# Row statistics of a diffusion backbone layer from token-major copies of x, projection in three PSUM banks, and a new order on VectorE

## The chip, the cores and the metric

The kernel runs on the eight cores of one Trainium2 chip, the same program on each, with other tokens. Its time is the device time of the slowest core in microseconds. A core has five engines that run side by side and meet by semaphores: TensorE (PE, matrix products into PSUM), VectorE (DVE), ScalarE (ACT), GpSimd (POOL) and SyncE (SP, which here only issues DMAs). Each engine takes its instructions in the order in which they are written.

## The reference

One layer is computed for 128 context tokens and 1024 latent tokens of 1024 channels. What matters here is its beginning:

```
sh1, sc1, g1, ... = split(silu(cvec) @ w_ada + b_ada)       # adaLN, six parts
h    = x * rsqrt(mean(x * x) + eps) * norm_mix * (1 + sc1) + sh1
proj = h @ w_in                                             # 512 pool columns, 512 state columns
pool = pooling mixer of proj[:, :512] over windows 2, 4, 8, 16
ssm  = bidirectional state-space mixer of proj[:, 512:]
x    = x + g1 * (concat(pool, ssm) @ w_out)
x    = x + g2 * mlp(adaLN(rmsnorm(x)))
```

The root mean square of a token is a factor of its whole row, so a projection of the unnormalised x, scaled by channel, can be multiplied by it afterwards.

## The kernel before, in words

Every core projects all 1152 tokens onto the 512 state columns, in nine tiles of 128 tokens: tiles 0 to 7 are latent, tile 8 is the context. x comes with channels on partitions (XR, three buffers). For tile t GpSimd multiplies x by the channel scales (scaled, L606), ScalarE rounds it to z_hi and keeps the neighbour tokens that the pooling mixer needs (tile_hi, L731), VectorE subtracts to get z_lo (tile_lo, L1106), and TensorE makes three products for each of eight channel blocks (project, L1397): high by high, high by low, low by high. The result of tile t lies in PSUM bank 4 or 5. VectorE multiplies it by the reciprocal root of the tile's tokens, adds the projected shift and writes the row (project_out, L1110). Projection t waits for row t-2, as it uses the same bank again.

The roots are made from x as well. ScalarE squares the tile (squares, L719), VectorE adds up the eight channel blocks in one reduction (square_sum, L1090), TensorE sums over partitions by a product with ones (sums, L1375), into bank 3, once by token on partitions and once spread over all partitions for the neighbour tokens, ScalarE takes the root (root, L725) and VectorE the reciprocal (recip, L1097). GpSimd scales x in place, so it first waits for the square.

Other work is woven into the loop over tiles. TensorE turns 16 pieces of a table of the state-space mixer inside projections 2 to 5 (turn_tables, L1425), ScalarE copies each (turned, L758), and TensorE waits for the copy of two pieces before; at tiles 2 and 4 it computes a half of an adaLN part (ada_half, L1442), and inside projection 8 it turns the first chunks of the rows (turn_chunks, L1414). VectorE makes its parts of the tables (table, L1072), three operations each, in the order that the list TABLES (L62) gives per tile; GpSimd makes the others (table_im, L595). In VectorE's loop (L1166) a tile's turn is: the reduction of tile t+2, z_lo of tile t+2, the tables, then row t. Before the loop stand three reductions, the first adaLN additions (mods_out, L984) and the first tables.

SyncE issues every large DMA from one list (L534 to L574): weight units of 1 MB into a ring of four buffers, each behind the wait for the unit that it replaces, and the tiles of x, each behind z_lo and the neighbour copy of the tile three before. After projection 8 TensorE computes the pooling mixer's products (L1486) with turns of chunks between them, which ScalarE copies (chunks_out, L802). Then come the mixer's states, folds and scans, the output projection and the MLP, which the change leaves as they are.

The functions that the change touches follow.

## Time and profile before

| | |
|---|---|
| runs shown | 418.53 and 420.76 us, median 419.64 |
| profiled execution | 412.69 us, span of its slowest core 410.9 us |
| spans of the eight cores | 405.8 to 410.9 us |
| mean granted TensorE clock of the cores | 0.920 to 0.949 of full speed |
| PE busy | 330.2 us (80% of the span), 3252 instructions |
| PEld busy (weight loads, beside PE) | 294.6 us (72%) |
| DVE busy | 310.6 us (76%), 576 instructions |
| ACT busy | 186.8 us (45%), 315 instructions |
| POOL busy | 147.6 us (36%), 190 instructions |
| DMA | 78.74 MB, mean 192 GB/s |
| chain that ended last | PE 46%, DVE 25%, POOL 15%, ACT 5%, DMA 2% |

The profile is of one execution, on the slowest of its cores. Times in it are microseconds from the start of the span unless marked ns. Busy shares are means over stages that have different limits, so they say little by themselves; the chain that ended last is followed back from the last instruction, at each step to what released it. A row of a timeline has the start, the duration, the engine, the line of the kernel, the operation with the names and shapes that it writes and reads, and in brackets how long the engine had been idle before it and what ended that. The granted clock is 1.00 where TensorE had its upper level (2.4 GHz) throughout and 0.50 where it had the lower (1.2 GHz).

### The profile page before, as it was taken

The page shows a single profiled execution, that of the slowest core. Times are in us where ns is not written, and L with a number is a line of the kernel's source. Part 1 is how long each engine was busy: PE and PEld are TensorE (multiplying, and loading weights), DVE is VectorE, ACT ScalarE, POOL GpSimd, SP SyncE. Part 2 cuts the span into 40 slices and gives each one's busy share as a digit, 9 for nine tenths or more (in the row PEclk, how much of TensorE's full clock was granted, in tenths as well). Part 3 has the DMA queues.
Part 4 walks back from the last instruction along what each step waited for, and adds up shares of the span by engine and source line. Part 5 has one row for each costly group of instructions (what it writes and reads, how often), then busy time and mean ns, then how long its engine had stood idle before and what let it go on. Part 6 is the DMA issues. An engine that isn't in the chain of part 4 may idle for free.

```text
span 410.9 us, 8093 instructions; the slowest of 8 cores (405.8 to 410.9 us)
## 1 busy us (share of the span) xinstructions
PE 330.2 (80%) x3252; PEld 294.6 (72%) x3252; DVE 310.6 (76%) x576; ACT 186.8 (45%) x315; POOL 147.6 (36%) x190
## 2 busy tenths in 40 slices
PE   1244967988987997997545889669999998999992
PEld 1133752876875796986433789569999998999992
DVE  5849854999998497896996649917989886766824
ACT  4025314545510814686214757416566574546421
POOL 0009357799797421999988000000000000000000
PEclk9999978999998999998668899889999999999998
DMA  7999478161500205707889743697878788687201
GB/s 204 299 339 350 156 220 293 52 257 51 207 2 0 35 18 204 234 3 90 254 197 345 250 161 120 244 302 260 275 256 283 248 276 299 210 277 244 91 2 57
DMA packets 21445, 78.74 MB, mean 192 GB/s; under 512 B 6816, under 2 KB 11040, under 8 KB 13088
## 3 DMA queue, kind: packets, MB, share of 16 engines
q1 hardware_dynamic: 20656, 78.08, 58.3%
q8 instruction: 26, 0.43, 0.4%
q10 hardware_dynamic: 752, 0.15, 0.2%
q14 instruction: 11, 0.09, 0.1%
HBM read 75.23 MB, written 0.62 MB: 185 GB/s over the span
## 4 chain that ended last, share of the span: by engine, by line
PE 46%; DVE 25%; POOL 15%; issue 6%; ACT 5%; DMA 2%; DVEq 0%; ACTq 0%; POOLq 0%
PE psum L1621 22%; PE psum L1622 8%; PE psum L1498 3%; DVE square_sum L1095 3%; PE psum L1364 3%; POOL states L406 2%; POOL states L409 2%; DVE w_lo L1123 2%; DVE psum L1078 2%; POOL fold_g L400 2%; POOL fold_g L401 2%; DVE z_lo L1108 2%; DMA raw<-stream 2%; DVE to_state_t L1080 2%; DVE to_state_t L1079 2%
## 5 line engine op out<-in xcount | busy, mean ns | idle before, releaser
L1123 DVE TENSOR_TENSOR w_lo<-raw,w_hi 128x2048 fp32r<-128x2048 f32 x36 | 82.5, 2291 | 27.1 <-ACT w_hi L756 27.1
L756 ACT ACTIVATE w_hi<-raw 128x2048 fp32r<-128x2048 f32 x36 | 68.7, 1911 | 24.2 <-PE psum L1622 20.5
L1621 PE MATMUL psum<-hidden,w_hi 128*128 128x288 f32 x256 | 63.5, 342 | 1.4 <-DVE hidden L1311 1.4
L1621 PE MATMUL psum<-h_mlp,w_hi 128*128 128x288 f32 x256 | 64.4, 346 | 0.0
L1622 PE MATMUL psum<-h_mlp,w_lo 128*128 128x144 f32 x256 | 59.2, 231 | 0.0
L1364 PE MATMUL psum<-raw,cond 128*32 128x128 f32 x768 | 35.4, 357 | 29.3 <-DVE mods L988 15.6
L1622 PE MATMUL psum<-hidden,w_lo 128*128 128x144 f32 x256 | 58.8, 230 | 0.0
L1364 PEld LDWEIGHTS psum<-raw,cond 128*32 128x32 f32 x768 | 29.6, 145 | 32.7 <-issue 26.4
L1622 PEld LDWEIGHTS psum<-h_mlp,w_lo 128*128 128x128 f32 x256 | 49.8, 194 | 0.0
L1621 PEld LDWEIGHTS psum<-hidden,w_hi 128*128 128x128 f32 x256 | 48.2, 188 | 1.6 <-DVE hidden L1311 1.6
L1621 PEld LDWEIGHTS psum<-h_mlp,w_hi 128*128 128x128 f32 x256 | 48.9, 191 | 0.4 <-issue 0.4
L1622 PEld LDWEIGHTS psum<-hidden,w_lo 128*128 128x128 f32 x256 | 49.1, 192 | 0.0
L1393 PE MATMUL psum<-w_in_hi,z_hi 128*128 128x512 f32 x72 | 32.2, 447 | 13.0 <-DVE proj L1117 7.1
L610 POOL TENSOR_TENSOR x<-x,scale 128x1024 f32<-128x1024 f32 x9 | 19.2, 2134 | 45.2 <-DVE scale L1131 29.5
L895 ACT ACTIVATE lo_sum<-psum 128x288 f32<-128x288 f32 x26 | 10.7, 411 | 48.0 <-PE psum L1622 48.0
L1394 PE MATMUL psum<-w_in_lo,z_hi 128*128 128x512 f32 x72 | 29.8, 414 | 0.0
L1395 PE MATMUL psum<-w_in_hi,z_lo 128*128 128x512 f32 x72 | 29.5, 410 | 0.0
L1260 DVE TENSOR_TENSOR gemm_sum<-lo_sum,psum 128x288 f32<-128x288 f32 x26 | 11.8, 453 | 20.5 <-ACT lo_sum L895 19.7
L1393 PEld LDWEIGHTS psum<-w_in_hi,z_hi 128*128 128x128 f32 x72 | 14.5, 201 | 15.7 <-issue 7.5
L717 ACT ACTIVATE ada_row<-psum 128x128 f32<-128x128 f32 x12 | 3.3, 276 | 46.0 <-PE psum L1364 45.9
L1557 PE MATMUL psum<-u_chunks,to_state 128*128 128x155 f32 x128 | 19.7, 302 | 2.8 <-DVE states L1227 2.2
L1557 PEld LDWEIGHTS psum<-u_chunks,to_state 128*128 128x128 f32 x128 | 17.3, 189 | 4.9 <-issue 3.3
(298 smaller groups left out, 725.4 us busy)
## 6 DMA issues: line engine op xcount, KB each, us to landing
raw<-stream SPq DMA_DIRECT2D x63, 1024.0 KB, 6.5
x<-x_tiles SPq DMA_DIRECT2D x9, 512.0 KB, 9.9
raw_in<-w_in_ssm SPq DMA_DIRECT2D x2, 1024.0 KB, 21.2
local<-kernels SPq DMA_DIRECT2D x8, 128.0 KB, 5.1
local<-kernels SPq DMA_DIRECT2D x16, 64.0 KB, 5.3
x_own_sb<-x_own SPq DMA_DIRECT2D x1, 576.0 KB, 8.2
y_out<-h_mlp_full SPq DMA_DIRECT2D x2, 288.0 KB, 2.3
b_raw<-b_in SPq DMA_DIRECT2D x1, 512.0 KB, 24.1
```

The costliest lines, as they stand in the source:

```text
L610: GP.tensor_tensor(x, x, SCL[0][:, :, cond_of(t):cond_of(t) + 1].to_broadcast([P, KB, P]), ALU.mult).then_inc(s.z, 1)
L756: S.activation(split_bufs(w)[0], raw_of(w)[:], ACT.Copy).then_inc(s.w_hi, 1)
L1095: V.tensor_reduce(SS[t % 2][:], SQ[:].rearrange("p k t -> p t k"), mybir.AxisListType.X, ALU.add).then_inc(s.sq_sum, 1)
L1123: tt(lo[:, c], raw_of(w)[:, c], hi[:, c].bitcast(F32), ALU.subtract).then_inc(s.w_lo_v, 1)
L1364: last = mm(ada_rows(h)[32 * t:32 * t + 32, :], CV[:, 4 * kh + k, :], RAW[n % RING][:, k * 512 + t * P:k * 512 + (t + 1) * P], start=(kh = ...
L1393: mm(out, sh, mh, start=first, stop=False)
L1394: mm(out, sh, ml, start=False, stop=False)
L1395: return mm(out, sl, mh, start=False, stop=last)
L1498: last = mm(PS[:, POOL_BANKS[i], 0:b - a], raw[k // 4][:, o:o + P], ZP[:, k].rearrange("p m j r -> p (m j r)")[:, a:b], start=(k == 0), st ...
L1557: last = mm(PS[:, state_bank(n), c * (ULAT + UROW):(c + 1) * (ULAT + UROW)], WT[:, g, c, :], UF[:, g, UPAD:], start=(c == 0), stop=True, s ...
L1621: mm(o[:, 0:HL], hi[:, c], rows[:, k, :], start=(first and k == k0), stop=(last and k == k1 - 1), skip_group_check=True)
L1622: ins = mm(o[:, 0:OWN], lo[:, c], rows[:, k, 0:OWN], start=False, stop=(last and k == k1 - 1), skip_group_check=True)
```

## The change

The host passes the tokens of x a second time, x_rows, with tokens on partitions and the 1024 channels in a row. SyncE loads these tiles into two buffers XT, tile t+2 behind the square of tile t. ScalarE squares a tile in place with an accumulator output, so that a token's sum of squares lands on its partition (SSC), and takes the root at once; VectorE's reductions, its two sum buffers, the buffer of squares and TensorE's sums per tile are gone. GpSimd scales x when x has landed. The spread sums of neighbour tokens are made once, behind projection 8: GpSimd multiplies the identity by the sums (SSD), between two of its last tables, and TensorE multiplies by ones (near_sums); two roots of ScalarE follow, now in front of the chunk copies.

Bank 3 is thereby free, and the projections go round banks 3, 4 and 5: projection t waits for row t-3. In VectorE's loop row t now stands first (from tile 1 on), then z_lo of tile t+2, then the tables, which are dealt out anew; z_lo and a table of tile 2 move in front of the loop. In ScalarE's loop the square and root of tile t+1 stand at the head of turn t, ahead of the copies of turned tables; its first part has root 0 between z_hi of tile 2 and adaLN half 3. Some small buffers move.

```diff
-TABLES = (((0, 2),), ((0, 3), (0, 4)), ((0, 5), (0, 6), (1, 6)), ((0, 7), (1, 7)), ((2, 0), (2, 1)), ((2, 2), (2, 3)),
-          ((2, 4), (2, 5)), ((2, 6),), ((2, 7),))
+TABLES = (((0, 3), (0, 4)), ((0, 5), (0, 6)), ((0, 7), (1, 6), (1, 7)), ((2, 0), (2, 1)), ((2, 2), (2, 3)), ((2, 4), (2, 5)),
+          ((2, 6), (2, 7)), (), ())
...
# SyncE
+        def load_x_rows(t):
+            if t >= 2:
+                sp.wait_ge(s.sq, t - 1)
+            sp.dma_start(XT[t % 2][:], x_rows[t]).then_inc(xt_in[t % 2], 16)
+
...
         load_x(2)
+        load_x_rows(0)
         sp.dma_start(CC[:].rearrange("p c g q -> p (c g q)"), c_in[:]).then_inc(s.c_in, 16)
+        load_x_rows(1)
         for t, units in ((3, (8, 9)), (4, (10, 11)), (5, ()), (6, (12, 13)), (7, ()), (8, (14, 15))):
             load_x(t)
+            load_x_rows(t - 1)
             for n in units:
                 load_unit(n)
+        load_x_rows(TILES - 1)
...
# GpSimd
         def scaled(t):
 
-            gp.wait_ge(s.sq, t + 1)
+            gp.wait_ge(x_in[t % 3], 16 * (t // 3 + 1))
...
-        for q in range(6, 8):
-            from_im(q)
+        from_im(6)
+        gp.wait_ge(s.sq, TILES)
+        gp.wait_ge(s.const_g, 1)
+        GP.tensor_tensor(SSD[:], ID[:, 0:3 * NR].rearrange("p (m r) -> p m r", m=3).unsqueeze(2).to_broadcast([P, 3, L, NR]),
+                         SSC[:, 0:L].unsqueeze(1).unsqueeze(3).to_broadcast([P, 3, L, NR]), ALU.mult).then_inc(s.ssd, 1)
+        from_im(7)
...
# ScalarE
-        def squares(t):
-            act.wait_ge(x_in[t % 3], 16 * (t // 3 + 1))
-            if t:
-                act.wait_ge(s.sq_sum, t)
-            S.activation(SQ[:], XR[t % 3][:], ACT.Square).then_inc(s.sq, 1)
-
         def root(t):
 
-            act.wait_ge(s.st_mm, t + 1)
-            n = 1 if t < L else 2
-            S.activation(RSC[:, t:t + n], PS[:, 3, STATS + t:STATS + t + n], ACT.Sqrt, bias=EPSB[:], scale=1.0 / D).then_inc(s.root, 1)
+            act.wait_ge(xt_in[t % 2], 16 * (t // 2 + 1))
+            S.activation(XT[t % 2][:], XT[t % 2][:], ACT.Square, accum_out=SSC[:, t:t + 1]).then_inc(s.sq, 1)
+            act.wait_ge(s.sq, t + 1)
+            S.activation(RSC[:, t:t + 1], SSC[:, t:t + 1], ACT.Sqrt, bias=EPSB[:], scale=1.0 / D).then_inc(s.root, 1)
...
         ada_out(0)
-        squares(0)
         ada_out(1)
         split_hi(W_SSM)
         tile_hi(0)
         split_hi(W_SSM + 1)
-        squares(1)
         tile_hi(1)
+        ada_out(2)
+        tile_hi(2)
         root(0)
-        squares(2)
-        ada_out(2)
         ada_out(3)
-        root(1)
-        tile_hi(2)
...
         for t in range(TILES):
-            if 2 <= t < TILES - 2:
-                squares(t + 2)
-            if t >= 2:
-                root(t)
+            if t + 1 < TILES:
+                root(t + 1)
             if 2 <= t < 6:
                 for i in range(4 * t - 8, 4 * t - 4):
                     turned(i)
...
-            if t == L - 1:
+            if t == TILES - 1:
+                act.wait_ge(s.st_mm, 1)
+                S.activation(RSC[:, CTX_STAT:CTX_STAT + 1], PS[:, 3, 3 * P:3 * P + 1], ACT.Sqrt, bias=EPSB[:], scale=1.0 / D).then_inc(s.near_root, 1)
                 act.wait_ge(s.wt_mm, 16)
...
# VectorE
-        def square_sum(t):
-
-            dve.wait_ge(s.sq, t + 1)
-            if t >= 2:
-                dve.wait_ge(s.st_mm, t - 1)
-            V.tensor_reduce(SS[t % 2][:], SQ[:].rearrange("p k t -> p t k"), mybir.AxisListType.X, ALU.add).then_inc(s.sq_sum, 1)
...
-            out, add, src = (v.rearrange("p (g q) -> p g q", g=G) for v in (P2C[:], SHB[cond_of(t)][:], PS[:, 4 + t % 2, :]))
+            out, add, src = (v.rearrange("p (g q) -> p g q", g=G) for v in (P2C[:], SHB[cond_of(t)][:], PS[:, 3 + t % 3, :]))
...
-        square_sum(2)
         mods_out(2)
+        tile_lo(2)
+        to_re(2)
         mods_out(3)
...
         for t in range(TILES):
-            if 1 <= t < TILES - 2:
-                square_sum(t + 2)
-            if t + 2 < TILES:
+            if t:
+                project_out(t)
+            if 0 < t < TILES - 2:
                 tile_lo(t + 2)
             for table_of, q in TABLES[t]:
                 (to_re if table_of == 0 else to_im if table_of == 1 else from_re)(q)
-            project_out(t)
+            if t == 0:
+                project_out(t)
...
# TensorE
+        def near_sums():
+
+            pe.wait_ge(s.ssd, 1)
+            pe.wait_ge(s.p2, L - 1)
+            for strip in range(4):
+                mm(PS[32 * strip:32 * strip + 32, 3, 3 * P:3 * P + 1], ID[:, 0:CTX_NEAR], SSC[:, L:L + 1], start=True, stop=True)
+            mm(PS[:, 3, 0:3 * P], ONES[:], SSD[:].rearrange("p m j r -> p (m j r)"), start=True, stop=True).then_inc(s.st_mm, 1)
...
             pe.wait_ge(s.z_lo, t + 1)
-            if t >= 2:
-                pe.wait_ge(s.p2, t - 1)
+            if t >= 3:
+                pe.wait_ge(s.p2, t - 2)
...
             if t >= 2:
-                sums(t)
                 project(t, range(4 * t - 8, 4 * t - 4) if t < 6 else ())
...
+        near_sums()
         for n in range(FIRST_POOL, FIRST_ADA3):
             unit_landed(pe, n)
```

## Rows read from the trace of the kernel before

**Rows 1.** TensorE's waits, 20 to 165: for whom, total us, times, longest.

```profile
PE psum L1393 <- DVE proj L1117: 7.1, 4, 3.0
```

**Rows 2.** Stages: busy us of PE, PEld, DVE, ACT, POOL, granted clock, DMA share, GB/s.

```profile
56.00:61.00 5.00, 4.11 (x65) 3.40 (x65) 0.32 (x3) 0.85 (x3) 1.27 (x1) 0.50 1.02 266
63.55:126.45 62.90, 53.78 (x400) 41.50 (x392) 55.48 (x70) 26.70 (x46) 55.24 (x42) 0.98 0.37 131
71.40:126.90 55.50, 47.82 (x368) 39.56 (x368) 53.83 (x68) 24.10 (x43) 48.09 (x38) 1.00 0.29 105
127.00:135.10 8.10, 8.09 (x33) 6.54 (x34) 4.89 (x9) 0.00 (x0) 4.62 (x18) 0.79 0.00 0
```

**Rows 3.** Groups of VectorE, 71 to 127: line, shapes, count, busy, mean ns, idle.

```profile
L1095 DVE TENSOR_REDUCE square_sum<-square 128x128 f32<-128x1024 f32 x6 | 12.1, 2013 | 0.0
L1108 DVE TENSOR_TENSOR z_lo<-x,z_hi 128x1024 fp32r<-128x1024 f32 x6 | 9.9, 1649 | 0.1
...
L1078 DVE TENSOR_TENSOR psum<-b_bar,psum 128x512 f32<-128x512 f32 x7 | 4.9, 693 | 0.1
```

**Rows 4.** The chain that ended last, 20 to 165: start, us, what.

```profile
23.92 1.86 DVE square_sum L1095
...
54.35 1.89 DVE square_sum L1095
...
61.42 5.81 PE psum L1464 x32
```

**Rows 5.** Timeline of VectorE: start, us, line, shapes, [idle before <-releaser].

```profile
42.93 1.22 DVE L1108 TENSOR_TENSOR z_lo<-x,z_hi 128x1024 fp32r<-128x1024 f32 x1 [1.01 <-ACT z_hi L735]
...
73.30 1.23 DVE L1108 TENSOR_TENSOR z_lo<-x,z_hi 128x1024 fp32r<-128x1024 f32 x1
...
81.62 1.87 DVE L1108 TENSOR_TENSOR z_lo<-x,z_hi 128x1024 fp32r<-128x1024 f32 x1
```

**Rows 6.** Timeline of TensorE, columns as in rows 5.

```profile
56.46 3.64 PE L1364 MATMUL psum<-raw,cond 128*32 128x128 f32 x64 [2.65 <-DVE mods L988]
...
71.63 0.47 PE L1393 MATMUL psum<-w_in_hi,z_hi 128*128 128x512 f32 x1 [1.30 <-DVE proj L1117]
...
76.06 0.60 PE L1435 MATMUL psum<-identity,to_state_t 128*128 128x128 f32 x4
...
100.29 1.95 PE L1364 MATMUL psum<-raw,cond 128*32 128x128 f32 x64 [1.73 <-DVE mods L988]
...
102.42 0.40 PE L1385 MATMUL psum<-square_sum,ones 128*128 128x48 f32 x2
...
127.01 0.62 PE L1393 MATMUL psum<-w_in_hi,z_hi 128*128 128x512 f32 x1 [3.04 <-DVE proj L1117]
...
135.08 1.40 PE L1498 MATMUL psum<-z_near,raw 128*128 128x368 f32 x4
```

**Rows 7.** Timeline of ScalarE, columns as in rows 5.

```profile
43.33 1.28 ACT L729 ACT_TABLE_LOAD   x1
...
74.46 0.24 ACT L729 ACTIVATE rstd_tiles<-psum,eps 128x1 f32<-128x1 f32 x1
...
80.55 0.51 ACT L737 ACTIVATE z_near<-x 128x384 f32<-128x384 f32 x1
...
102.48 1.05 ACT L723 ACTIVATE square<-x 128x1024 f32<-128x1024 f32 x1
...
117.80 0.57 ACT L801 ACTIVATE rstd_near<-psum,eps 128x384 f32<-128x384 f32 x1
...
135.28 0.99 ACT L807 ACTIVATE u_chunks<-psum 128x448 f32<-128x448 f32 x1 [10.98 <-PE psum L1395]
```

**Rows 8.** DMA issues within 8:12, 53.4:55 and 74:75: size, us to landing.

```profile
raw<-stream SPq DMA_DIRECT2D x1, 1024.0 KB, 23.7
...
x<-x_tiles SPq DMA_DIRECT2D x1, 512.0 KB, 9.9
...
x<-x_tiles SPq DMA_DIRECT2D x1, 512.0 KB, 3.2
```

More of the change, by code:

```diff
@@ L188, in build @@
     RS = [small(f"rstd{i}", [P, OWN]) for i in range(2)]
+    o_rs = base[0] - 1152
     RSC = small("rstd_tiles", [P, TILES + 1])
-    SS = [small(f"square_sum{i}", [P, P]) for i in range(2)]
+    SSC = small("square_sums", [P, TILES])
     EDGE = small("edge_sb", [P, NEAR])
@@ L209, in build @@
     DS, DD = small("d_skip", [SP, G]), at("d_diag", [SP, G, 2, SP], R_A)
-    SQ = small("square", [P, KB, P])
+    XT = [small("x_by_token0", [P, D])]
     TMG = small("table_tmp_g", [P, 4, L, SP])
@@ L229, in build @@
              "dve", "pool", "act_dt", "act_ex", "act_sin", "tab", "pow_ready", "b_ready", "tb_v", "tb_g", "wt_mm", "wt_ready",
-             "ca_v", "ca_g", "cc_ready", "sq", "sq_sum", "st_mm", "root", "rinv", "scl", "z", "near", "shp", "sh_mm", "shr", "csel", "shb_mm", "shb",
+             "ca_v", "ca_g", "cc_ready", "xt_in0", "xt_in1", "sq", "ssd", "st_mm", "root", "rinv", "scl", "z", "near", "shp", "sh_mm", "shr", "csel", "shb_mm", "shb",
              "near_root", "pad", "z_hi", "z_lo", "w_hi", "w_lo_v", "w_lo_g",
@@ L238, in build @@
     unit_in = [s.unit0, s.unit1, s.unit2, s.unit3]
+    xt_in = [s.xt_in0, s.xt_in1]
     x_in = [s.x_in0, s.x_in1, s.x_in2]
@@ L1373, in ada_turn @@
                 mm(late_columns(h), ROW[h % 2][:], ID[:].rearrange("p (t m) -> p t m", t=4)[:, :, 0:2], start=True, stop=True).then_inc(s.ada_t, 1)
-        def sums(t):
-            pe.wait_ge(s.sq_sum, t + 1)
-            if t:
-                pe.wait_ge(s.root, t)
-            if t == TILES - 1:
-                pe.wait_ge(s.near_root, 1)
-            last = mm(PS[:, 3, STATS + t:STATS + t + 1], SS[t % 2][:], ONES[:, 0:1], start=True, stop=True)
-            if t < L:
-                near = PS[:, 3, 0:3 * P].rearrange("p (m j r) -> p m j r", m=3, j=L)[:, :, t, :]
-                last = mm(near, ONES[:], SS[t % 2][:, 0:3 * NR].rearrange("p (m r) -> p m r", m=3), start=True, stop=True)
-            else:
-                for strip in range(4):
-                    last = mm(PS[32 * strip:32 * strip + 32, 3, STATS + CTX_STAT:STATS + CTX_STAT + 1], SS[t % 2][:, 0:CTX_NEAR], ONES[:, 0:1], start=True, stop=True)
-            last.then_inc(s.st_mm, 1)
+        def near_sums():
[4 more added lines that the diff above has]
+            mm(PS[:, 3, 0:3 * P], ONES[:], SSD[:].rearrange("p m j r -> p (m j r)"), start=True, stop=True).then_inc(s.st_mm, 1)
         def three(out, stat, mov, first, last):
@@ L1406, in project @@
                     pe.wait_ge(s.w_lo_g, k // 4 + 1)
-                last = three(PS[:, 4 + t % 2, :], (ZH[t % 2][:, k, :], ZL[t % 2][:, k, :]), (WIH[:, k, :], WIL[:, k, :]), k == 0, k == KB - 1)
+                last = three(PS[:, 3 + t % 3, :], (ZH[t % 2][:, k, :], ZL[t % 2][:, k, :]), (WIH[:, k, :], WIL[:, k, :]), k == 0, k == KB - 1)
                 if k % 2 == 0 and turns:
@@ L1427, in turn_tables @@
             q = i // 2
-            pe.wait_ge(s.tb_v, q + 1 if q < 6 else 8 + 2 * (q - 6))
+            pe.wait_ge(s.tb_v, q + 1 if q < 6 else 3 + q)
             pe.wait_ge(s.tb_g, min(q + 1, 6))
@@ L1449, in _ @@
         ada_turn(1)
-        sums(0)
         project(0)
-        sums(1)
         project(1)
@@ L1503, in ctx_projection @@
         def ctx_projection():
-            pe.wait_ge(s.near_root, 1)
-            pe.wait_ge(s.root, TILES)
+            pe.wait_ge(s.near_root, 2)
             for half in range(2):
@@ L1808 @@
         x_tiles = np.stack([tile(xs[t]) for t in tiles] + [tile(xp[ctx])])
+        x_rows = np.stack([xs[t] for t in tiles] + [xp[ctx]])
         x_own = tile(np.concatenate([xp[ctx[L:L + OWN_C]], xs[own]]))
```

27 lines of the change are left out of this document (12 added, 15 removed).

## The prediction

> **What bounds the kernel now.** I read the granted clocks of the cores first (no die stands out), then the chain of waits from 20 to 165 us, then the stages, then each engine's timeline between 20 and 143 us. Tiles and projections are numbered 0 to 8.
>
> TensorE waits at the head of four projections for a projection row of VectorE, because a PSUM bank is not free [rows 1]. In the stretch that holds projections 2 to 7, VectorE is busy for 53.8 of 55.5 us and TensorE for 47.8 [rows 2]: VectorE is the bound. What fills it is in [rows 3]: six reductions of squared tiles, 12.1 us; six z_lo, 9.9 us; the tables, three operations of 0.69 us each. Ahead of the stretch two more reductions lie on the chain, each in front of an adaLN addition on which TensorE's next half waits [rows 4]. So 12.1 us of the stretch's bound and up to 3.75 us ahead of it are what this change can take; behind 135 us it touches nothing but two ScalarE roots and one TensorE group.
>
> **Ahead of the projections.** The reduction at 23.92 goes: 1.86 us on the chain. The one at 39.96 I cost at nothing: VectorE idles 1.01 us behind it for z_hi of tile 1 [rows 5], and that comes from GpSimd, which keeps its times. The reduction at 54.35 goes: 1.89 us, and the addition behind it comes 3.75 us sooner. TensorE then starts adaLN half 3 after a gap of some 1.3 us instead of 2.65. Before, that half ran at the lower level (0.50 granted in that window [rows 2]) and took 3.64 us; the half behind a gap of 1.73 us ran at the upper level and took 1.95 [rows 6]. That is 1.7 us; but the order of ScalarE now has tile 0's root in front of this half's copy, with a pass of 1.05, a table load of 1.28 and a root of 0.24 us [rows 7], which ends some 0.6 us after the half. I take 1.1. The shift products at 61.42 (5.81 us, [rows 4]) follow that half and may gain from a higher clock as well, at most some 2 us as the half does; I leave that to the range. Projection 2 no longer waits for row 0 (1.3 us, [rows 6]) nor for a sum (0.4). Its start moves from 71.63 to 71.63 - 1.86 - 1.89 - 1.1 - 1.7 = 65.1.
>
> **Projections 2 to 8.** They take 135.08 - 71.63 = 63.45 us now. Out of it come: three waits for rows, 7.1 - 1.3 = 5.8 us [rows 1]; the wait of 1.73 for an adaLN addition behind a reduction; what projection 8 loses by beginning at the lower level behind a gap of 3.04 us [rows 6], 8.1 x (1 - 0.79) = 1.7 us by its granted clock [rows 2]; and seven sums of some 0.4 us [rows 6], 2.8 together. What is left, 51.4 us, is TensorE's own work.
>
> Then what is late next. VectorE's line gets 12.1 us shorter: 41.7 us of work against TensorE's 45 to 127 us, so TensorE is the bound. With three banks projection t waits for row t-3, done long before. A projection with turns takes 7.4 us, VectorE needs 0.75 + 1.65 + 2 x 2.1 = 6.6 us beside it, 8.7 where there are three tables, but there TensorE has an adaLN half of 1.95 us, too. Only at the end is VectorE late: row 7 stands behind two tables, and the first chunk turn inside projection 8 needs it. I count 1.0 us.
>
> ScalarE now has, per tile, a square of 1.05 and a root of 0.24 us (the square was there before) ahead of its copies of turned tables. An accumulator output is not in this trace. It costs between nothing (the sum is made in the same pass) and 0.3 us (a whole instruction on one column takes 0.24 [rows 7]); I take nothing and leave 0.3 to the range. At the start three roots come together: the shift copies end at 65.7; roots 1 and 2 end at 68.5; z_hi and z_near of tile 3 (1.05 + 0.51) at 70.1; root 3 needs token-major tile 3, issued when root 1 has squared its buffer, at 66.8. A lone 512 KB tile lands in 3.2 us [rows 8], so at 70.0. Root 3 ends at 71.5 and the first turned copy (0.6) at 72.1, but the third turn of projection 2 wants it 4.43 us after its start [rows 6], at 69.5: a new stall of 2.6 us. Later roots have the length of two projections for their transfer.
>
> Sum: 65.1 + 51.4 + 1.0 + 2.6 = 120.1 for the end of projection 8, against 135.1: 15.0 us earlier.
>
> **GpSimd and the queues.** GpSimd no longer waits for squares; its 55.2 us of work [rows 2] begin at some 56 instead of 63.55, and with some 4 us between instructions the table in front of the diagonal ends at about 111, the diagonal (384 elements) at 112, eight before it is wanted. SyncE's queue gets nine tiles more, 4.7 MB; units 8 to 11 and tiles 3 to 8 stand behind their waits. Units 10 and 11 now wait for the square of root 1, too (66.8), but are wanted at about 92; tile 5, behind them, lands at about 77 (66.8 and 9.9 as in [rows 8]), some 3 us after GpSimd is free for it and 6 before ScalarE wants it. No cost.
>
> **Behind projection 8.** The sums are now spread after it: four short products and one of 384 columns, about 1.0 us by the product of 368 columns, of which two (four records) take 1.40 us [rows 6]. ScalarE's two roots, 0.24 and 0.57 [rows 7], stand in front of the chunk copies, which today start 0.2 us after projection 8 [rows 7] and set TensorE's pace to 143 us. So 1.8 us is given back. All that follows moves with it: the window means, the folds, the weights.
>
> The net is 13.2 us. The profiled execution took 412.7 us (span 410.9); 399.5 would be its successor. The runs' median is 419.64, 1.7% above it; in that proportion 406.2, and I predict 406.
>
> **A rule against it.** The two z_lo at 73.30 and 81.62 took 1.23 and 1.87 us, the second beside a GpSimd operation [rows 5]; I use their mean of 1.65.
>
> The Trainium skill, page "SBUF — State Buffer", section "Who interferes with whom", says that a VectorE operation with two SBUF inputs and a GpSimd operation that reads SBUF exclude each other, while a reduction never takes part. By that rule only harmless work leaves VectorE, and GpSimd, no longer held back, meets z_lo more often. The trace agrees on z_lo. Were all six to take what the slowest take, some 0.6 us more each, VectorE would gain 3.6 us of work, of which its slack takes most: 407.
>
> **Rivals.** (a) The tile of token rows lands late, or the new stall lets the clock fall. Behind two weight units a tile lands in 9.9 us [rows 8]; root 3 would then end 6.7 us later and all of it shows in projection 2. A gap of 2.65 us was followed by the lower level, one of 1.73 was not [rows 6], and 2.6 is near the first; that would cost some 4 us. For it: root 3 is at the head of ScalarE's line. Against: what is issued at 55 has landed by 65 (9.9 us), so the queue is empty then. The gain falls to 5 to 9 us: 411 to 415. Chance 0.17.
>
> (b) The change doesn't do what it says: VectorE stands waiting at each row, since it takes the row ahead of tables, and the tables are done no sooner. For it: row t stands in front of z_lo of tile t+2. Against: TensorE has z_lo of tile t+1 already while it does projection t+1, so no loop closes. Within 2%, about 417. Chance 0.06.
>
> (c) Slower. Root t signals SyncE, which only then issues token-major tile t+2, and root t+2 blocks ScalarE until it lands; turned copies and z_hi queue behind. The loop takes a landing plus 1.3 us for two tiles and decides from a landing of about 14 us on. The longest landing in the trace is 23.7 us [rows 8]; with it root 3 ends at 92, 5 at 117, 7 at 142, and projection 8 at about 145: with the 1.8 us, 12 us later, 431. Against: that landing belongs to the first 45 us, when the queue was full, and from 71.4 on the transfers take 0.29 of the engines' time [rows 2]. Chance 0.04.
>
> (d) The forecast, 0.73.
>
> **Numbers.** Two per cent (8.4 us) is about what a measurement here tells from no change. The forecast's own range is 401 to 410: the clock at the shift products gives 2 to 3 us more, the accumulator and z_lo take 3 to 4. The range of 8 in 10 reaches into (a): 400 to 414. Faster by over 2%: 0.73 of (d) and 0.05 of (a), 0.78. Within: 0.12 of (a) and 0.06 of (b), less what of (b) is slower by over 2%, 0.17. Slower: 0.05.
>
> **What would show it.** No reductions on VectorE and none of its rows in TensorE's waits; the start of projection 2 at 65 and its end at 75; the end of projection 8 at 120; token-major tiles landing in 3 to 10 us; the chunk copies 2 us behind projection 8; the distance from there to the end unchanged. A TensorE wait for turned copies inside projections 3 to 5, or for z_lo, would make it wrong.

## The result and the profile after

The changed kernel takes 409.4 us (median of 27 runs) against 418.3 us (26 runs of the kernel before): ratio 0.988, 95% interval 0.985 to 0.991. That is 1.2% less where 3.2% were forecast; 409.4 lies inside the range of 400 to 414, but the gain is little more than a third of the forecast one. The profiled execution took 409.37 us, with a span of 407.6 us, 3.3 us shorter than before where 13.2 had been summed. (The two medians are over all runs, but the ratio leaves out slow ones, in which the cores of one die had a lower granted clock, so it is not the quotient of the medians; the profiled execution of the run with rows last, told below, is such a slow one, and only waits are read from its trace.)

The first lines of the page of the changed kernel, core 6, the slowest; it is core 6 that the rows of before show, too:

```profile
span 407.6 us, 8017 instructions; the slowest of 8 cores (398.5 to 407.6 us)
...
PE 330.6 (81%) x3220; PEld 293.0 (72%) x3220; DVE 297.3 (73%) x568; ACT 188.4 (46%) x325; POOL 151.2 (37%) x191
```

VectorE lost 13.3 us of work (310.6 before). The next thing to see is the spread: in the profiled executions the cores lay 5.1 us apart before and lie 9.1 us apart now. (Over the executions that the ratios count it is 4.0 to 11.8 before, 7.3 in the median, and 5.6 to 11.9 now, 9.4 in the median.) The time is the slowest core's, and that one gained 3.3 us while the median core gained 6.0.

TensorE's waits in the stretch of [rows 1], 20 to 165 us (for whom, total us, times, longest), of the changed kernel:

```profile
PE psum L1362 <- DVE mods L993: 12.7, 3, 8.8
...
PE psum L1425 <- ACT to_state L770: 3.3, 1, 3.3
...
PE psum L1452 <- DVE shift_padded L1149: 2.1, 1, 2.1
```

The waits for rows of [rows 1] (7.1 us, four times) are gone, and no wait for a bank has come instead. (On six of the other cores TensorE waits 0.3 to 1.3 us for row 7 inside projection 8.) Three others are there: for the padded shift, for turned copies, and for an adaLN addition (one of the three in that line). TensorE's timeline shows each at its place: start, us, line, shapes, [idle before <-releaser].

```profile
58.55 3.64 PE L1452 MATMUL psum<-w_in_hi,shift_padded 128*32 128x512 f32 x16 [2.06 <-DVE shift_padded L1149]
61.97 3.10 PE L1452 MATMUL psum<-w_in_lo,shift_padded 128*32 128x512 f32 x16
...
67.27 0.80 PE L1383 MATMUL psum<-w_in_hi,z_hi 128*128 128x512 f32 x1
...
75.72 1.09 PE L1425 MATMUL psum<-identity,to_state_t 128*128 128x128 f32 x4 [3.25 <-ACT to_state L770]
...
81.43 1.95 PE L1362 MATMUL psum<-raw,cond 128*32 128x128 f32 x64
...
100.83 2.65 PE L1362 MATMUL psum<-raw,cond 128*32 128x128 f32 x64 [2.48 <-DVE mods L993]
...
129.19 0.24 PE L1378 MATMUL psum<-square_sums,identity 128*32 128x1 f32 x8
```

Projection 2 starts at 67.27 (71.63 before, 65.1 forecast) and lasts to the adaLN half at 81.43, 14.2 us; before and in the sum without a stall it is about 7.4. Projection 8 ends at 129.19, where the spread sums begin (135.08 in [rows 6], 120.1 forecast). The windows of the changed kernel, columns as in [rows 2], show the granted clock of the stretch ahead of that projection, of the projection itself and of the one behind it:

```profile
62.00:67.90 5.90, 5.08 (x25) 1.62 (x18) 1.93 (x4) 1.22 (x3) 4.32 (x5) 0.80 0.68 236
67.90:81.80 13.90, 10.56 (x55) 7.82 (x57) 7.40 (x12) 8.21 (x16) 8.61 (x7) 0.75 0.76 247
81.80:100.80 19.00, 16.55 (x141) 13.46 (x131) 17.73 (x24) 11.81 (x21) 17.61 (x13) 1.00 0.88 290
...
63.55:126.45 62.90, 56.27 (x372) 43.74 (x365) 45.82 (x66) 30.75 (x57) 52.48 (x43) 0.91 0.59 198
```

In the last line VectorE is busy 45.8 of 62.9 us (55.5 in [rows 2]): it is the bound no longer, as forecast, but TensorE does not fill the stretch either, and its granted clock is 0.91 where it was 0.98.

**The stall in projection 2.** ScalarE's timeline of the changed kernel, same columns:

```profile
68.37 1.05 ACT L737 ACTIVATE x_by_token<-x_by_token 128x1024 f32<-128x1024 f32 x1
69.31 0.19 ACT L737 ACTIVATION_READ_ACCUMULATOR x_by_token<-x_by_token 128x1 f32 x1
69.54 0.29 ACT L739 ACTIVATE rstd_tiles<-square_sums,eps 128x1 f32<-128x1 f32 x1
...
73.61 1.06 ACT L737 ACTIVATE x_by_token<-x_by_token 128x1024 f32<-128x1024 f32 x1 [1.05 <-DMA x_by_token<-x_rows]
...
75.00 1.06 ACT L770 ACTIVATE to_state<-psum 128x512 f32<-128x512 f32 x2
```

Roots 1, 2 and 3 stand in front of the first turned copy, and root 3 waits for token tile 3, which is issued when root 1's square is done: the chain of waits (start, us, what), in which the shift products stand, too, has it as 4.06 us of DMA.

```profile
58.55 6.57 PE psum L1452 x32
...
69.53 4.06 DMA x_by_token<-x_rows
```

So the mechanism is the forecast's; the stall is 3.25 instead of 2.6 us. But behind it TensorE runs at the lower level: four turns took 0.60 us in [rows 6] and take 1.09 here.

**The shift copy.** First the copy in the kernel before, then VectorE's and GpSimd's timelines of the changed kernel on core 6, then the same two instructions on core 1, which ends 9 us sooner, with the shift products behind them:

```profile
61.19 0.18 DVE L1153 COPY shift_padded<-mods 128x16 f32<-128x16 f32 x1
...
56.80 1.70 DVE L1149 COPY shift_padded<-mods 128x16 f32<-128x16 f32 x1
...
56.56 1.90 POOL L622 TENSOR_TENSOR x<-x,scale 128x1024 f32<-128x1024 f32 x1
...
56.37 0.18 DVE L1149 COPY shift_padded<-mods 128x16 f32<-128x16 f32 x1
...
56.41 1.90 POOL L622 TENSOR_TENSOR x<-x,scale 128x1024 f32<-128x1024 f32 x1
...
56.60 1.92 PE L1452 MATMUL psum<-w_in_hi,shift_padded 128*32 128x512 f32 x16 [1.05 <-DVE shift_padded L1149]
58.34 1.90 PE L1452 MATMUL psum<-w_in_lo,shift_padded 128*32 128x512 f32 x16
```

On core 1 the copy starts 0.04 us ahead of GpSimd's scaling and takes 0.18 us; on core 6 it starts 0.24 us behind and takes 1.70, ending when the scaling ends. It is cores 0, 2, 6 and 7 that lose this, in the profiled execution, and on all four the copy ends with the scaling; they start projection 2 at 65.9 to 67.3, the others at 61.9 to 62.4, and end 3 to 9 us later than those. The Trainium skill, page "SBUF — State Buffer", section "Who interferes with whom", says that copies can enter a mode with the port pair shared with GpSimd, and that of two such operations the first issued holds the pair for its whole length; these four rows of copy and scaling agree with it.

The copy is the smaller part of what core 6 loses here. It ends 2.0 us later than on core 1, and then the products behind it take 6.57 us (5.81 before) where core 1 needs 3.64: they ran at the lower level. So too on the other three late cores, while the four early ones took 1.92 and 1.90 us for the two groups. Over the changed kernel and the variants in the table below, the products ran in part at the lower level on 20 of 25 cores whose copy took over 0.8 us, and on 11 of the 71 others, so a late copy makes it likely but is not the only way to it.

**The adaLN addition.** VectorE's timeline of the changed kernel ahead of the half at 100.83:

```profile
92.70 2.83 DVE L1105 TENSOR_TENSOR z_lo<-x,z_hi 128x1024 fp32r<-128x1024 f32 x1
95.45 0.68 DVE L1159 COPY psum<-pow_from 128x512 f32<-128x512 f32 x1
...
100.51 0.17 DVE L993 TENSOR_TENSOR mods<-psum,vectors_sb 128x8 f32<-128x8 f32 x1
```

The reduction that stood in front of it is gone; a z_lo, a copy and two tables of three operations stand there instead. The z_lo took 2.83 us; the groups of VectorE from 67.9 to 130 us, columns as in [rows 3], show what all six took:

```profile
L1105 DVE TENSOR_TENSOR z_lo<-x,z_hi 128x1024 fp32r<-128x1024 f32 x6 | 11.2, 1866 | 2.4 <-ACT z_hi L745 2.4
```

That is 1.3 us more in all than in [rows 3]. The 0.6 us that the prediction feared for each was paid by three of the six, which took 2.20 to 2.83 us; the mean is 0.2 us up.

### The profile page after: what moved, and what is told of

The parts are those of the page before. It is cut to its first block, busy times and chain, and to the rows that moved or that the text cites. A ratio compares the mean times of both kernels' runs of the same rounds, so it can differ in the third digit from the quotient of the medians.

```text
span 407.6 us, 8017 instructions; the slowest of 8 cores (398.5 to 407.6 us)
## 1 busy us (share of the span) xinstructions
PE 330.6 (81%) x3220; PEld 293.0 (72%) x3220; DVE 297.3 (73%) x568; ACT 188.4 (46%) x325; POOL 151.2 (37%) x191
## 4 chain that ended last, share of the span: by engine, by line
PE 51%; DVE 19%; POOL 15%; ACT 6%; issue 5%; DMA 3%; DVEq 0%; ACTq 0%; POOLq 0%
PE psum L1608 23%; PE psum L1609 8%; PE psum L1486 3%; PE psum L1362 3%; POOL states L409 2%; POOL states L412 2%; DVE w_lo L1120 2%; PE psum L1383 2%; PE psum L1385 2%; PE psum L1384 2%; POOL fold_g L403 2%; POOL fold_g L404 2%; DMA raw<-stream 2%; PE psum L1452 2%; DVE z_lo L1105 2%
## 5 line engine op out<-in xcount | busy, mean ns | idle before, releaser
L1608 PE MATMUL psum<-hidden,w_hi 128*128 128x288 f32 x256 | 65.0, 348 | 1.4 <-DVE hidden L1309 1.4
L1608 PEld LDWEIGHTS psum<-hidden,w_hi 128*128 128x128 f32 x256 | 49.3, 193 | 1.6 <-DVE hidden L1309 1.6
L1609 PEld LDWEIGHTS psum<-hidden,w_lo 128*128 128x128 f32 x256 | 50.1, 196 | 0.0
L1258 DVE TENSOR_TENSOR gemm_sum<-lo_sum,psum 128x288 f32<-128x288 f32 x26 | 11.8, 453 | 20.3 <-ACT lo_sum L900 19.5
L833 ACT ACTIVATE states<-psum 64x256 f32<-64x256 f32 x64 | 14.8, 279 | 13.1 <-PE psum L1544 11.7
## 6 DMA issues: line engine op xcount, KB each, us to landing
x_by_token<-x_rows SPq DMA_DIRECT2D x9, 512.0 KB, 11.9
```

Source lines behind the costliest of these rows:

```text
L833: S.activation(dst[f], columns[f].rearrange("p c (r e) -> p c e r", e=L), ACT.Copy).then_inc(s.s_ev, 1)
L1608: mm(o[:, 0:HL], hi[:, c], rows[:, k, :], start=(first and k == k0), stop=(last and k == k1 - 1), skip_group_check=True)
L1609: ins = mm(o[:, 0:OWN], lo[:, c], rows[:, k, 0:OWN], start=False, stop=(last and k == k1 - 1), skip_group_check=True)
```

## The experiments

Each run was timed beside the kernel before. Ratios are against that, with 95% intervals; edits are against the changed kernel and shown in part. The marks below are read from the timelines of all eight cores and given as their median, in us: the start of projection 2, of the adaLN half behind it and of the next half, of the pooling products (0.9 us of spread sums behind the end of projection 8, except before), of the first fold of GpSimd, and the span.

```
                              proj 2   half   half   pool  folds    span   ratio [interval]
before                         69.9   77.4   98.4  133.2  160.7   409.0
the change                     64.2   77.9   96.4  125.1  153.3   403.0   0.988 [0.985, 0.991]
e1  roots 1 and 2 early        62.8   75.7   94.9  124.2  152.3   400.5   0.978 [0.971, 0.984]
e2  adaLN addition first       65.2   77.9   96.0  124.2  153.1   401.5   0.982 [0.975, 0.989]
e3  shift copy on ScalarE      62.5   76.6   95.2  124.4  152.5   400.6   0.980 [0.974, 0.986]
e4  e1 + e2 + e3               62.8   73.4   90.4  118.6  147.7   396.5   0.969 [0.962, 0.977]
e5  turned copies first        64.6   73.6   91.2  121.1  150.8   398.5   0.984 [0.981, 0.987]
e6  e4 + e5                    63.5   71.6   88.7  118.7  148.4   395.9   0.972 [0.968, 0.977]
e7  two banks                  64.7   78.3   96.7  125.1  153.1   401.9   0.990 [0.984, 0.996]
e9  filled stall               62.5   75.2   93.2  121.8  149.9   397.7   0.985 [0.981, 0.988]
e10 e6 + GpSimd's order        62.9   71.0   88.0  117.3  147.2   395.0   0.968 [0.965, 0.971]
e11 e4 + GpSimd's order        63.2   73.3   91.1  119.4  148.9   396.2   0.978 [0.976, 0.981]
e12 e10 with two banks         64.5   72.0   88.9  117.9  148.9   396.3   0.980 [0.973, 0.987]
```

From the folds to the end it is 247 to 250 us in every row. From the pooling products to the folds it is 28.1 to 31.0 us in the rows behind the first, and longer where those products come sooner, so a part of what is won ahead is given back there.

These marks come from one execution of each kernel, and a median of eight cores can mislead: in the change the pooling products start at 122.0 to 124.0 us on four cores and at 126.2 to 130.1 on the others. Where it matters, the mean of the eight cores is given, too.

**My theory** after the result: three mishaps of the new order (the shift copy beside GpSimd, the turned copies behind the root with the clock that falls, the adaLN addition behind tables) take the missing time. **The rival:** the stretch is bound by something else (transfers, GpSimd, the third bank), and undoing any of them only moves the wait.

**e1, roots early.**

```diff
             S.activation(CC[:, 1], CC[:, 1], ACT.Copy, scale=-1.0).then_inc(s.cc_ready, 1)
+        root(1)
+        root(2)
...
-            if t + 1 < TILES:
+            if 2 <= t < TILES - 1:
                 root(t + 1)
```

> Roots 1 and 2 move ahead of the shift copies, into the 8.65 us in which ScalarE waits for the shift products. Theory A (the loss sits in projection 2: root 3 waits for token-major tile 3 at the head of ScalarE's line, the stall of 3.25 us lets the clock fall, and what follows runs at the lower level): token-major tile 3 is issued some 10 us sooner, the stall inside projection 2 is gone, the clock stays at the upper level, projection 2 takes 7.5 us instead of 13.9, and the kernel is 5 to 6 us faster than the changed kernel (about 403 where that is 409). Theory B (VectorE's order bounds the stretch from projection 2 to adaLN half 5, so the stall is hidden behind VectorE's tables): projection 2 is as short, but adaLN half 5 still waits for its addition and less than 2 us are gained.

The median gained 0.9 us at the pooling products and the mean 2.8; the ratio is 0.010 under the change's, some 4 us. The cores fall apart: from the start of projection 2 to the half it takes 8.1 to 10.0 us on four of them and 13.4 to 16.4 on the other four. On core 6, ScalarE's timeline, the issue of its token tile 3 (KB, us to landing), and SyncE's timeline of issues:

```profile
70.69 1.06 ACT L737 ACTIVATE x_by_token<-x_by_token 128x1024 f32<-128x1024 f32 x1 [6.19 <-DMA x_by_token<-x_rows]
...
x_by_token<-x_rows SPq DMA_DIRECT2D x1, 512.0 KB, 14.0
...
53.69 0.91 SPq L529 DMA_DIRECT2D raw<-stream  x2
54.70 0.80 SPq L540 DMA_DIRECT2D x<-x_tiles  x1
56.64 0.33 SPq L534 DMA_DIRECT2D x_by_token<-x_rows  x1
```

SyncE's timeline of the change on the same core:

```profile
55.01 1.11 SPq L540 DMA_DIRECT2D x<-x_tiles  x1
69.53 0.33 SPq L534 DMA_DIRECT2D x_by_token<-x_rows  x1
69.91 0.91 SPq L529 DMA_DIRECT2D raw<-stream  x2
```

The tile is issued at 56.64, 13 us sooner than in the change, but two weight units and an x tile were issued 1.9 to 3.0 us ahead of it and are still on their way. It lands 14.0 us later. In the change nothing was in flight ahead of it (the DMA share is 0.02 in the 3 us before), and it landed in 4.1 us, though two units were issued right behind it. ScalarE stands idle for it for 6.19 us, with the copies queued behind. An earlier issue alone doesn't cure a consumer that stands in front of other work.

**e2, the adaLN addition ahead of the tables.** `mods_out` moves from the head of VectorE's next turn to right behind the row, ahead of z_lo and the tables.

```diff
             if t:
                 project_out(t)
+            if t - 1 in ADA_AT:
+                mods_out(ADA_AT[t - 1])
             if 0 < t < TILES - 2:
```

> The adaLN additions of halves 4 and 5 stand right behind their row instead of behind that turn's tables on VectorE. Theory B (the addition of half 4, made at 100.5 behind z_lo, a copy and two tables, holds half 5 on TensorE): TensorE's wait of 2.48 us ahead of half 5 is gone, that half runs at the upper level (1.95 instead of 2.65 us), and the kernel is 2 to 3 us faster than the changed one. Theory A (only projection 2 loses): no difference beyond 0.5 us, since the time is lost again at the next wait.

From half to half it takes 16.8 or 16.9 us on seven cores, against 17.8 to 20.0 in the change: the wait is gone and no other came there, 1.5 us on the median core. On the eighth it takes 20.7, with a wait of 2.08 us for a turned copy in projection 3. In the kernel's time one term of three is too small to be seen: its interval overlaps the change's.

**e3, the shift copy on ScalarE.**

```diff
-        V.tensor_copy(SHP[:, :, 0:2], MOD[:, SH1]).then_inc(s.shp, 1)
...
+        act.wait_ge(s.mods, 4)
+        S.activation(SHP[:, :, 0:2], MOD[:, SH1], ACT.Copy).then_inc(s.shp, 1)
```

> The small copy of the shift columns, 1.70 us on VectorE beside GpSimd's scaling of tile 3 where it took 0.18 before, is made by ScalarE. Theory C (GpSimd, no longer held back by the squares, now starts that scaling just ahead of the copy and blocks it): the copy takes about 0.2 us, the shift products start 1.5 us sooner and the kernel is 1 to 1.5 us faster. Rival: TensorE's products at the lower level take up the difference, or root 3's transfer, which hangs on the shift copies alike, moves along and nothing is lost: then the full 1.5 us, no more.

```profile
56.99 0.22 ACT L786 ACTIVATE shift_padded<-mods 128x16 f32<-128x16 f32 x1 [0.32 <-DVE mods L995]
```

In ScalarE's timeline of this run the copy takes 0.22 us. Projection 2 starts at 61.4 to 63.6 on seven cores (64.8 on one), and the shift products take 1.92 and 1.90 us on those seven. The spans of this execution are 399.4 to 402.0: the slowest is 5.6 us shorter than the change's, the median 2.5. That narrow spread is luck: in the four other executions that the ratio counts the cores lie 6.8 to 10.6 us apart.

**e4, all three.** The three edits above together.

> The three edits together. If the three losses stand one behind the other, the gains add up: 5.5 + 2.5 + 1.5, some 8 to 10 us under the changed kernel, 12 to 14 under the kernel before, which is what was forecast for the change. If one wait only takes the place of another, the sum stays under 7 us.

At the pooling products single gains of 0.9, 1.0 and 0.7 us become 6.5 by the median. By the mean of the eight cores 2.8, 1.5 and 1.5 become 5.9, and by the median span 2.5, 1.5 and 2.4 become 6.5: the gains add up, and the rival, that a wait only moves, is out for these three. The ratio is 0.019 under the change's, some 8 us, the lower end of the first expectation. Against the kernel before it is 14.6 us at the pooling products, where the forecast (15.0 less 1.0 for the spread sums) has 14.0. Two cores still lose 5.5 us to turned copies.

**e5, turned copies ahead of the root** in ScalarE's turn: root(t+1) stands behind the copies, z_hi and the adaLN copy; nothing else is changed.

> In each turn of ScalarE the square and root of tile t+1 stand behind the copies of turned tables, z_hi and the adaLN copy instead of ahead of them. Theory A' (the loss in projection 2 is the order on ScalarE's line: whatever delays root 3, transfer or squares, stops TensorE's turns): the wait for turned copies inside projection 2 falls from 2.4 to 4.9 us per core to under 0.7, projection 2 takes 7.5 to 8 us on every core, and the end of projection 8 comes 4 to 6 us sooner than in the changed kernel (median core 125.1, then about 120). Rival (the transfer itself bounds: row 3 now waits for root 3 on VectorE and z_lo of tile 5 behind it): TensorE's waits move to z_lo or to the adaLN addition and under 2 us are gained.

TensorE's only wait for a turned copy in projection 2, on core 6 of this run, where root 3's square comes behind the copies, at 77.50:

```profile
72.23 0.63 PE L1425 MATMUL psum<-identity,to_state_t 128*128 128x128 f32 x4 [0.73 <-ACT to_state L770]
```

On every core the wait is at most 0.7 us, and to the half it takes 9.0 us (13.8 on the median in the change). 4.1 us come of it at the pooling products, and some of that is given back up to the folds (29.7 us from there against 28.2).

**e6, all four** (e4 and e5).

> Roots 1 and 2 early, the shift copy on ScalarE, adaLN additions behind their row, and roots behind the turned copies, all four. If the three losses are the whole of it, projection 2 starts at 62 to 63 on every core and lasts 7.5, the end of projection 8 comes at 115 to 117, the folds at 144 to 146, and the kernel takes 394 to 398 by its profile, 4% under the kernel before. If a transfer or VectorE takes over, it is no better than the three edits without this one (median core's projection 8 end at 118.6).

No better than e4. ScalarE's timeline of core 0 says why:

```profile
102.16 1.06 ACT L745 ACTIVATE z_hi<-x 128x1024 fp32r<-128x1024 f32 x1 [3.28 <-POOL x L622]
...
108.53 1.06 ACT L745 ACTIVATE z_hi<-x 128x1024 fp32r<-128x1024 f32 x1 [3.53 <-POOL x L622]
```

With TensorE that far ahead, GpSimd is late: its scalings of tiles 7 and 8 stand behind its tables. Here the rival holds: the wait has moved.

**e7, two banks.** Banks 4 and 5 in turn, projection t waits for row t-2 as before the change.

> The changed kernel with projections in banks 4 and 5 alone, as before, so that projection t waits for row t-2. Theory: with rows ahead of tables, row t-2 is made as soon as projection t-2 ends, so the third bank is worth little: at most one row (0.9 us) per projection where VectorE is late, under 1.5 us in all. Rival (the third bank is what frees TensorE): the waits of 7 us for rows come back.

TensorE waits 1.7 to 1.8 us for row 0 ahead of projection 2, on every core, and the pooling products start as in the change. The third bank is worth nothing here: without it VectorE's new order, row first, has the other rows done in time.

**e8, rows last.** Row t at the end of VectorE's turn, behind z_lo and tables, with three banks.

> The changed kernel with row t behind the tables of its turn on VectorE, as before, but with three banks and no reductions. Theory: three banks make up for late rows, TensorE waits little more (row 7 and the turns of chunks in projection 8, 1 to 3 us) and z_lo of tile t+2 comes sooner, so the time is within 1% of the changed kernel. Rival (the order on VectorE carries the gain): 5 us or more are lost.

Ratio 0.993 [0.989, 0.997] against the change's 0.988 [0.985, 0.991], which points to some 2 us without settling it. TensorE's wait for row 7 inside projection 8 is 1.0 to 2.4 us on all cores (none to 1.3 in the change).

**e9, the stall filled.** Twelve more products, whose result nobody reads, stand in front of the third turn of projection 2, where TensorE would stand idle.

```diff
+            if i == 2:
+                pe.wait_ge(s.p2, 1)
+                for _ in range(12):
+                    mm(PS[:, 3, :], ZH[0][:, 0, :], WIH[:, 0, :], start=True, stop=True)
             pe.wait_ge(s.tb_v, q + 1 if q < 6 else 3 + q)
```

> The changed kernel with twelve more products of 512 columns inside projection 2, in front of its third table turn, into bank 3 behind a wait for row 0; their result is overwritten and nobody reads it. They take some 2.6 us at the upper level, about as long as TensorE stands idle there. In the changed kernel projection 2 starts at 64.2 and adaLN half 4 at 77.9 on the median core, 13.7 us against 7.5 before. Theory (the stall and the lower clock behind it are two costs): the stall of 2.4 to 4.9 us stays, now filled, but the clock does not fall, so the distance is 10 to 11.5 us, and the end of projection 8 comes 2 to 3 us sooner than 125.1. Rival (the turned copies pace all of projection 2, the clock only fills time that TensorE would wait anyway): the distance stays at 13 to 14 us, with waits for copies in place of slow products, and the end of projection 8 stays at 125.

TensorE on core 2, first of this run, then of the change:

```profile
67.12 2.90 PE L1421 MATMUL psum<-w_in_hi,z_hi 128*128 128x512 f32 x12
71.66 0.63 PE L1429 MATMUL psum<-identity,to_state_t 128*128 128x128 f32 x4 [1.65 <-ACT to_state L770]
```

```profile
76.90 1.09 PE L1425 MATMUL psum<-identity,to_state_t 128*128 128x128 f32 x4 [4.46 <-ACT to_state L770]
...
82.08 1.95 PE L1362 MATMUL psum<-raw,cond 128*32 128x128 f32 x64
```

The stall is as long (2.90 and 1.65 us against 4.46), but the clock stays at the upper level behind it, on all eight cores; in the change seven of eight fall to the lower level in what is left of the projection. From the third turn to the half it takes 3.1 us here, and 3.1 to 5.7 in the change, 4.6 on the median and 5.7 on core 6. So the clock alone cost 1.5 us on the median core and 2.6 on the slowest. The distance from projection 2 to the half is 12.5 us on the median, more than the 10 to 11.5 of the theory, since the stall itself is longer than I had put it, and less than the rival's 13 to 14. The pooling products start 3.3 us sooner than in the change, but 1.6 of that lies ahead of the edit, in the start of projection 2; the ratio of 0.985 is not told apart from the change's.

**e10 and e11, GpSimd's order.** One late table behind each scaling of tiles 5 to 8, the rest behind, on top of e6 and of e4.

```diff
-            for q in ((0, 1) if t == 5 else (2, 3) if t == 6 else (4,) if t > 6 else ()):
-                from_im(q + t - 7 if t > 6 else q)
-        from_im(6)
+            if t > 4:
+                from_im(t - 5)
+        for q in range(4, 7):
+            from_im(q)
```

> The four edits together (roots 1 and 2 early, shift copy on ScalarE, adaLN addition ahead of the tables, turned copies ahead of the root), and GpSimd makes one late table behind each of its scalings of tiles 5 to 8 instead of two, two, one and one; the rest follow, and the diagonal keeps its place behind seven tables. Theory (with the four edits GpSimd is the next bound, z_hi of tiles 7 and 8 waits 3.3 and 3.5 us for it on one core): the end of projection 8 comes 2 to 3 us sooner than the 118.7 of the four edits, time about 400 against 402. Rival (those waits lie beside other work, or VectorE is as full): 118 to 119 and 402 as before.

> As the run with the same new order of GpSimd, but with three edits: the turned copies stay behind the root. Theory: the same 2 to 3 us sooner than the 118.6 of the three edits at the end of projection 8, time about 400. Rival: 118 to 119 and 402.

e10 has the lowest time of the study: 399.35 us, 0.968 [0.965, 0.971], spans 392.4 to 397.1; e4's wider interval holds all of e10's, so the two are not told apart by time. From projection 2 to the half it takes 8.1 us on every core, and TensorE is busy without a break:

```profile
62.00:71.00 9.00, 8.92 (x48) 6.41 (x50) 7.75 (x13) 4.85 (x8) 5.15 (x5) 1.00 1.01 311
71.00:88.00 17.00, 16.98 (x149) 13.69 (x152) 15.64 (x22) 10.34 (x19) 16.29 (x13) 1.00 1.00 333
```

(windows of e10 on core 3, columns as in [rows 2]). The gain over e6 at the pooling products is 1.4 us, half of the 2 to 3 expected. e11 missed its expectation: 119.4 us there against e4's 118.6, and 403.57 us, so GpSimd's new order gains nothing while the copies stand behind the root. e11 differs from e10 only in that the copies stay behind the root; it is 2 us behind at those products, and two of its cores take 14.5 and 16.5 us from projection 2 to the half. The intervals of e10 and e11 lie apart. So e5's edit does matter, once GpSimd is out of the way; e6 against e4 could not show it.

**e12, e10 with two banks.**

> The five edits (roots 1 and 2 early, shift copy on ScalarE, adaLN addition ahead of the tables, turned copies ahead of the root, GpSimd's late tables one by one) with two PSUM banks for the projections instead of three: projection t waits for row t-2 again. In the changed kernel itself the third bank moved the end of projection 8 by nothing, although TensorE then waited 1.7 to 1.8 us for row 0 ahead of projection 2. Theory (there the wait was swallowed by the stall for turned copies behind it, which became shorter by as much): with the stall gone the wait of some 1.5 us for row 0 shows in full, the pooling products start at 118.5 to 119.5 on the median core against 117.3, and the time is some 1 to 2 us more than 399.4. Rival (the third bank is worth nothing, other waits of the stretch take the place of this one): 117 to 117.8 and the same time.

TensorE waits 1.7 us for row 0 on every core; projection 2 starts 1.6 us later, and at the pooling products 0.6 is left of that by the median and 1.2 by the mean. One part of the difference is projection 2 itself, 0.6 us shorter because its first product takes 0.47 us behind the wait instead of 0.79. The median lies between the two expectations. The time's ratio is 0.012 above e10's, some 5 us and much more than the marks have, and its interval is wide; what the third bank is worth in time stays open.

## Why the prediction was wrong, point by point

What held: the reductions and the waits for rows are gone, TensorE and not VectorE bounds the stretch, the sum for TensorE's own work (51.4 us, and 1.0 for row 7) is within 0.4 us of what the clean version shows (e10: from 62.9 to 0.9 us ahead of 117.3, 53.5 us on the median core, 0.7 of it a projection 2 of 8.1 instead of 7.4). Adding the stages up on core 6, the end of projection 8 came 5.9 us sooner instead of 15.0; the 9.1 missing us are in three steps. That 409.4 us still lies inside the range is in part luck: the range reached up to 414 for a late tile or a falling clock in projection 2 alone, and the shift copy and the adaLN wait, 4.7 of the 9.1 us, were not in it.

1. **"Its start moves to ... 65.1."** It was 67.27: 2.2 us. The sum for VectorE had no cost for the shift copy. The text itself put GpSimd's work at "some 56 instead of 63.55" and asked of the meeting with VectorE only what it does to z_lo. At 56 it meets the copy on which the shift products wait, 1.70 us instead of 0.18; and these, behind a gap of 2.06 us, took 6.57 us where the 5.81 of [rows 4] had been kept with a hope of less. On core 1, where the copy came first, they took 3.64, and projection 2 started at 62.44, 2.7 us sooner than forecast. That projection 2 starts by 63.6 on seven cores and by 64.8 on all in e3, where only the copy moves, shows the cause; that the late copy also brings the lower level is shown only as what mostly goes with it.

2. **"A new stall of 2.6 us."** The mechanism was right; with 3.25 us the stall was 0.65 longer, the landing 4.06 instead of 3.2, and 0.19 us came per tile for reading the accumulator, inside the bound of 0.3. What was mis-sized is the price behind it: rival (a) had the clock fall, with a chance of 0.17, and it fell on seven cores of eight. On core 6 that is 2.6 us by e9. Another 0.6 us is the first product of projection 2, which took 0.80 us instead of the 0.47 of [rows 6]. That is not the clock: it was granted in full there (1.00 from 67.27 to 68.10), and the first product takes as long on all eight cores and in e10. Behind a wait for row 0 it takes 0.47, as in e12 and before; why stays open. So projection 2 lasts 14.2 us instead of 10.0. The two gaps of [rows 6], 1.73 without a fall and 2.65 with one, had 2.6 next to the one with a fall; that spoke for far more than 0.17.

3. **"The wait of 1.73 for an adaLN addition behind a reduction"** was taken out whole. It is 2.48 us. The step asked what was removed and not what stands in front of the addition in the new order: TABLES puts two more tables there, and z_lo took 2.83 us beside GpSimd. (The 1.65 used for z_lo is the mean of the six in [rows 3]; the two named beside it have 1.55.) The three steps make 8.9 of the 9.1 us. The rest is a balance: the half behind this wait took 2.65 us instead of 1.95, and the 1.0 us for row 7 did not come on core 6.

Behind projection 8, 1.8 us was to be given back, and from there to the folds it is 1.6. The last 1.0 us that core 6 lost lies between the folds and the end, in 249.4 us instead of 248.4; the cores of the kernel before differ by 4 us there, so I read nothing from it.

The rival (b), that the change doesn't do what it says, did not happen, nor did (c), the loop through SyncE, but that came nearer than its 0.04. "Later roots have the length of two projections for their transfer" was wrong for token tile 4: issued right behind tile 3, two weight units and an x tile, it landed in 10.5 to 13.7 us, where (c) decides from 14. On six cores ScalarE waited 0.5 to 3.9 us for it, and on three of these TensorE then waited 0.4 to 1.8 us for a turned copy in projection 3, which the prediction had named as a sign of being wrong; core 6 is not among the six. From tile 5 on, the token tiles landed while ScalarE had other work. What stood against (a), "the queue is empty then", was right for the landing (4.06 us) and beside the point.

GpSimd was costed at nothing, since it "begins at 56". It had 5.51 us of waiting for x tile 5 at 82.41, forecast to land at 77. On the change itself that costs little, as TensorE is late, too; in e6 it is the next bound.

## What to carry to other kernels

When an engine is set free to start sooner, list what it now runs beside, instruction by instruction: here a copy of 16 columns, off every list of costly work, put projection 2 back by some 4 to 5 us on half the cores, 2 of them by itself and the rest in products that ran at a lower clock behind it, where a removed reduction had given 1.9. A new stall is priced with the clock behind it, and a wait that ends behind a removed instruction is priced by what stands in that place afterwards. Three edits that each gave 0.7 to 1.0 us by the median core gave 6.5 together, but by the mean of the cores the gains simply add up: where the cores fall into groups, look at all of them before you call an edit small or two edits coupled. And an edit that gains nothing may gain once the next bound is out of the way, as putting the copies ahead of the root did with GpSimd's new order.

## What the hardware showed

- An accumulator output of ScalarE is a second instruction, ACTIVATION_READ_ACCUMULATOR of 0.18 to 0.19 us, behind an activation that takes the 1.05 us it took without one.
- A VectorE copy of 128x16 took 0.17 to 0.18 us when it started ahead of GpSimd's two-input operation by 0.04 us, and 1.70 us when it started 0.24 us behind; on all four cores on which it came behind, it ended with that operation. On ScalarE it took 0.22.
- In the change seven of eight cores fell to the lower level behind a stall of 2.4 to 4.9 us; core 1 kept the upper level behind one of 3.51, and in e4 two cores kept it behind 2.28 and 2.93. The length of the gap alone does not tell which.
- One token tile of 512 KB landed in 4.1 us with nothing in flight ahead of it and two units of 1 MB issued right behind it, and in 14.0 us when two units and an x tile had been issued up to 3 us ahead of it. What stands in front counted, not what stands behind.
- The first product of projection 2 took 0.80 us at a granted clock of 1.00 when it followed the products ahead of it without a gap, and 0.47 behind a wait of 1.67 us (e12). The cause is open.
